# Memory keys split over the layer, token-tile order for mix, xo and router, and a rewritten norm chain

**Profile.** One profiled execution on the slowest core, in us unless ns is written; L12 is line 12 of the kernel. 1 busy time (PEld: TensorE's weight loads), 2 busy tenths in 40 slices (PEclk: granted clock), 3 DMA queues, 4 the chain that ended last, 5 costly groups with the idle time before them and its releaser, 6 DMA issues.

```text
span 1748.3 us, 20830 instructions
## 1 busy us (share of the span) xinstructions
PE 1631.3 (93%) x7908; PEld 888.5 (51%) x7909; DVE 420.4 (24%) x858; ACT 282.4 (16%) x550; POOL 80.1 (5%) x124
## 2 busy tenths in 40 slices
PE   6999999989999999989889999999899999999996
PEld 4878677564333333333367885865633333333332
DVE  2141211042222222222222312111522222222223
ACT  1031011021111111111121310110311111111111
POOL 2000011040000000000010000200300000000000
PEclk8999999999999999999989999999999999999998
DMA  9164343448999999999870734434599999999995
GB/s 298 60 258 175 125 164 127 145 164 337 409 409 409 409 409 409 410 410 410 333 282 1 293 140 168 145 128 166 192 359 409 409 409 409 410 410 409 409 410 232
DMA packets 157587, 509.65 MB, mean 292 GB/s; under 512 B 12768, under 2 KB 16960, under 8 KB 157008
## 3 DMA queue, kind: packets, MB, share of 16 engines
q1 hardware_dynamic: 152576, 508.59, 75.2%
q10 hardware_dynamic: 4720, 0.02, 0.2%
q0 software_dynamic: 224, 0.12, 0.0%
HBM read 507.64 MB, written 1.05 MB: 291 GB/s over the span
## 4 chain that ended last, share of the span: by engine, by line
PE 59%; SPq 29%; DMA 5%; issue 3%; DVE 2%; ACT 1%; DVEq 0%; ACTq 0%; POOL 0%; POOLq 0%
PE work L678 38%; SPq L502 29%; PE work L976 9%; PE work L1006 5%; DMA arena<-in_w_up 4%; PE work L894 2%; PE moe_sum L937 2%; PE moe_sum L882 1%; PE work L704 1%; PE moe_sum L929 0%; PE work L772 0%; DMA par_all<-in_w_conv 0%; DMA ring<-in_w_in 0%; PE work L993 0%; PE work L793 0%
## 5 line engine op out<-in xcount | busy, mean ns | idle before, releaser
L678 PE MATMUL work<-XT,ring 128*128 128x256 f32 x1280 | 278.2, 379 | 1.1 <-DVE arena L1426 1.1
L976 PE MATMUL work<-ring,arena 128*64 128x512 f32 x1152 | 260.0, 597 | 16.2 <-DMA ring<-in_w_up 12.9
L678 PEld LDWEIGHTS work<-XT,ring 128*128 128x128 f32 x1280 | 242.7, 190 | 35.7 <-DVE arena L1426 1.9
L1006 PE MATMUL work<-ring,hidden 128*64 128x512 f32 x768 | 175.4, 599 | 1.0 <-DVE hidden L1620 1.0
L976 PEld LDWEIGHTS work<-ring,arena 128*64 128x64 f32 x1152 | 77.7, 136 | 169.8 <-issue 139.9
L678 PE MATMUL work<-ring,arena 128*128 128x512 f32 (+1 forms) x336 | 140.6, 579 | 8.3 <-DVE arena L1469 3.4
L1627 DVE TENSOR_TENSOR out_lo<-work,out_hi 128x512 fp32r<-128x512 f32 x128 | 88.5, 692 | 231.1 <-ACT out_hi L1214 231.1
L1616 DVE SCALAR_TENSOR_TENSOR hidden<-hidden,slot_gate,work 128x256 f32<-128x256 f32 x64 | 30.8, 481 | 440.9 <-ACT hidden L1210 440.9
L1214 ACT CAST out_hi<-work 128x512 fp32r<-128x512 f32 x128 | 75.1, 587 | 212.5 <-PE work L1006 212.5
L1210 ACT ACTIVATE hidden<-work 128x256 f32<-128x256 f32 x64 | 24.6, 385 | 514.7 <-PE work L976 514.7
L678 PEld LDWEIGHTS work<-ring,arena 128*128 128x128 f32 x336 | 63.3, 190 | 82.7 <-issue 72.9
(11 more groups left out here) (218 smaller groups left out, 1438.6 us busy)
## 6 DMA issues: line engine op xcount, KB each, us to landing
ring<-in_w_gate SPq DMA_DIRECT2D x96, 1024.0 KB, 16.5
ring<-in_w_up SPq DMA_DIRECT2D x96, 1024.0 KB, 18.7
ring<-in_w_down SPq DMA_DIRECT2D x96, 1024.0 KB, 17.0
arena<-in_w_gate SPq DMA_DIRECT2D x32, 1024.0 KB, 16.3
arena<-in_w_up SPq DMA_DIRECT2D x32, 1024.0 KB, 18.3
arena<-in_w_down SPq DMA_DIRECT2D x32, 1024.0 KB, 17.2
ring<-in_w_in SPq DMA_DIRECT2D x28, 1024.0 KB, 13.1
ring<-in_w_mix_out SPq DMA_DIRECT2D x8, 1024.0 KB, 12.5
```

What stands on the lines that cost most here:

```text
L678: mm = pe.matmul(dst, a, b, start=(k == 0), stop=(k == len(pairs) - 1))
L976: mm = pe.matmul(work[0][rows, :], xg[b][c][:, k * P + e * TT * SLOTS:k * P + (e + 1) * TT * SLOTS], wgu[:, :, e, c % (KC // 2), :], start ...
L1006: mm = pe.matmul(w[rows, :], hidT[:, c, rows], wd[:, e, c, half * BANK:(half + 1) * BANK], start=(c == 0), stop=(c == 1))
```

**Timings so far.**

| | before |
|---|---|
| median of 3 runs | 1751.42 us (1749.9 to 1751.66) |
| profiled execution, own time | 1750.09 us |
| its span | 1748.3 us |
| PE busy | 1631.3 us (93%) |
| PE weight loads busy | 888.5 us (51%) |
| DVE / ACT / POOL busy | 420.4 / 282.4 / 80.1 us |
| read from HBM | 507.64 MB, 291 GB/s over the span |
| mean granted TensorE clock | 0.988 |

**Task.**

```python
def reference(x, mem, ...):
    for l in range(2):
        mix = parallel_mixer(x, ...)          # short convolution branch + latent attention, gated,
                                              #   (sigmoid(g_a)*y_a + sigmoid(g_b)*y_b) @ w_mix_out
        x = layer_norm(ALPHA * x + mix, ln1_g, ln1_b)
        xat = memory_cross_attention(x, mem, ...)   # q = x@w_xq, k = mem@w_xk, v = mem@w_xv, 4 heads,
                                              #   softmax(q k / 16) v @ w_xo; mem is the same in both layers
        x = layer_norm(ALPHA * x + xat, ln2_g, ln2_b)
        ffn = moe_ffn(x, ...)                 # router, 8 of 64 experts per token, and a shared expert
        x = layer_norm(ALPHA * x + ffn, ln3_g, ln3_b)
    return x
```

**Patch.**

1. The first half of the memory keys (`xk0`) becomes the first stage and the first load of each layer, ahead of the transposes of the tokens. The second half (`xk1`) stays between mix and `xT1`. The keys get a buffer of their own, `xg_more`.
2. `b` is computed after the `rankT` transposes instead of ahead of them.
3. mix and xo are computed for token tile 0 (both halves of the columns), then tile 1. The first mix job waits for `y` two chunks at a time instead of for all eight.
4. Transposed norms go tile by tile: a job holds four 128 x 128 blocks of one tile, and evictions have 128 columns instead of 256. The router does tile 0 ahead of the transposes of tile 1.
5. In the norms, the epsilon and the negative shift (-mean times 1/deviation) move from GpSimd to VectorE; GpSimd keeps the power. VectorE writes its half of `XN` for tile 0 before it adds tile 1. ScalarE takes `xk1` after it has normalized instead of before.
6. SyncE no longer loads x and no longer waits for the small tables before it sends for weights. ScalarE sends for x, after `mem` has landed.

```diff
-    ("xT0", 4), ("cq", 2), ("ckv", 2), ("c", 2), ("h", 2), ("b", 2), ("rankT", 3), ("uq", 4), ...
+    ("xk0", 2), ("xT0", 4), ("cq", 2), ("ckv", 2), ("c", 2), ("h", 2), ("rankT", 3), ("b", 2), ("uq", 4), ...
-    ("ya", 4), ("yb", 4), ("mix", 4), ("xk", 4), ("xT1", 4), ...
+    ("ya", 4), ("yb", 4), ("mix", 4), ("xk1", 2), ("xT1", 4), ...
...
-        xkT = view(2 * K, KC, MEM_LEN)
+        xkT = xg_more[:, :, :].rearrange("p a (b m) -> p (a b) m", b=2)
...  # SyncE
             sp.dma_start(mem_sb, m2.rearrange("(t p) d -> p t d", p=P)).then_inc(mem_loaded, 16)
-            sp.dma_start(X[:, :, :], x2.rearrange("(t p) d -> p t d", p=P)).then_inc(x_loaded, 16)
-
-            sp.wait_ge(small_loaded, SMALL_LOADS * 16)
...
-            for stage in ("mix", "xk", "xq", "xv", "xo"):
+            for stage in ("xq", "xv"):
                 last_job[stage + "0"], last_job[stage + "1"] = (stage, 1), (stage, 3)
+            for stage in ("mix", "xo"):
+                last_job[stage + "0"], last_job[stage + "1"] = (stage, 2), (stage, 3)
+            last_job["xk0"], last_job["xk1"] = ("xk0", 1), ("xk1", 1)
...  # GpSimd
-                        inverse_root(ln_rstd[:, t:t + 1], moments[:, 2 * t + 1:2 * t + 2],
-                                     LN_EPS / ALPHA ** 2 if which == 2 else LN_EPS, ln_rstd_ready)
-                        alone(pool, ln_rstd_ready, l * 6 + (2 * which + t + 1))
-                        step(pool.tensor_tensor(ln_shift[:, t:t + 1], moments[:, 2 * t:2 * t + 1],
-                                                ln_rstd[:, t:t + 1], ALU.mult))
-                        settle()
-                        pool.tensor_scalar(ln_shift[:, t:t + 1], ln_shift[:, t:t + 1], -1.0, None, ALU.mult
-                                           ).then_inc(ln_shift_ready, 1)
+                        inverse_root(ln_rstd[:, t:t + 1], moments[:, 2 * t + 1:2 * t + 2], ln_rstd_ready)
...  # TensorE
+            def norm_arrives(l, stage, tiles):
+                def arrived(k):
+                    if k % (KC // 2) == 0:
+                        for t in tiles:
+                            bank, n = job(stage, 2 * t + k * 2 // KC)
+                            if n > seen.get(bank, -1):
+                                pe.wait_ge(taken[bank], l * BANK_USES[bank] + n)
+                                seen[bank] = n
+                return arrived
...
-            def transpose_norm(l, stage, norms):
+            def transpose_norm(l, stage, norms, t):
                 for half in range(2):
-                    pe.wait_ge(norm_ready[half], l * 6 + 2 * norms + 2)
-                for i in range(4):
+                    pe.wait_ge(norm_ready[half], l * 6 + (2 * norms + t + 1))
+                for i in (2 * t, 2 * t + 1):
                     w = open_job(l, stage, i)
-                    for c in range(2):
-                        for t in range(TT):
-                            mm = pe.transpose(w[:, (c * TT + t) * P:(c * TT + t + 1) * P],
-                                              XN[:, t, 2 * i + c::KC], ident[:, :])
+                    for j in range(KC // 2):
+                        c = (i % 2) * (KC // 2) + j
+                        mm = pe.transpose(w[:, j * P:(j + 1) * P], XN[:, t, c::KC], ident[:, :])
                     close_job(mm, stage, i)
...
-                transpose_norm(l, "xT0", 0)
+                s = wait_load(uses, "xk0")
+                for i in range(2):
+                    by_feature(l, "xk0", i, memT, chunks(s, KC, BANK), i * 2 * P)
+                for t in range(TT):
+                    transpose_norm(l, "xT0", 0, t)
...
-                pe.wait_ge(y_ready, l * 4 + 4)
+                def y_arrives(c):
+                    if c % 2 == 0:
+                        pe.wait_ge(y_ready, l * 4 + (c // 2 + 1))
                 for i in range(4):
-                    s = wait_load(uses, f"mix{i // 2}")
-                    by_token(l, "mix", i, i % 2, yT, chunks(s, KC, BANK), BANK)
-                for i in range(4):
-                    s = wait_load(uses, f"xk{i // 2}")
-                    by_feature(l, "xk", i, memT, chunks(s, KC, BANK), (i % 2) * 2 * P)
-                transpose_norm(l, "xT1", 1)
+                    s = wait_load(uses, f"mix{i % 2}")
+                    by_token(l, "mix", i, i // 2, yT, chunks(s, KC, BANK), BANK, arrived=y_arrives if i == 0 else None)
+                s = wait_load(uses, "xk1")
+                for i in range(2):
+                    by_feature(l, "xk1", i, memT, chunks(s, KC, BANK), i * 2 * P)
+                for t in range(TT):
+                    transpose_norm(l, "xT1", 1, t)
...
-                    s = wait_load(uses, f"xo{i // 2}")
-                    by_token(l, "xo", i, i % 2, xoT, chunks(s, KC, BANK), BANK)
-                transpose_norm(l, "xT2", 2)
+                    s = wait_load(uses, f"xo{i % 2}")
+                    by_token(l, "xo", i, i // 2, xoT, chunks(s, KC, BANK), BANK)
                 s = wait_load(uses, "down_router")
-                w = open_job(l, "router")
                 for t in range(TT):
+                    transpose_norm(l, "xT2", 2, t)
+                    if t == 0:
+                        w = open_job(l, "router")
                     mm = accumulate(w[:, t * P:(t + 1) * P], [...], norm_arrives(l, "xT2", (t,)))
...  # ScalarE
+            act.wait_ge(mem_loaded, 16)
+            act.dma_start(X[:, :, :], x2.rearrange("(t p) d -> p t d", p=P)).then_inc(x_loaded, 16)
...
+                take_xk(l, 0)
                 norm_transposed(l, "xT0", 2)
...
-                for i in range(4):
-                    w = wait_filled(act, l, "xk", i)
-                    take(act.copy(xkT[:, 2 * i:2 * i + 2, :], w[:, :].rearrange("p (m t) -> p m t", m=2)), l, "xk", i)
                 normalize(l, 0)
+                take_xk(l, 1)
                 norm_transposed(l, "xT1", 0)
...  # VectorE
+                def shift(t):
+                    dve.wait_ge(ln_rstd_ready, l * 6 + (2 * which + t + 1))
+                    dve.scalar_tensor_tensor(out=ln_shift[:, t:t + 1], in0=moments[:, 2 * t:2 * t + 1], scalar=-1.0,
+                                             in1=ln_rstd[:, t:t + 1], op0=ALU.mult, op1=ALU.mult
+                                             ).then_inc(ln_shift_ready, 1)
+                for t in range(TT):
+                    for half in range(2):
+                        cols = slice(half * BANK, (half + 1) * BANK)
+                        if stage:
+                            w = wait_filled(dve, l, stage, 2 * t + half)
+                            take(dve.scalar_tensor_tensor(out=X[:, t, cols], ...), l, stage, 2 * t + half)
+                            settle()
+                        step(dve.bn_stats(...))
+                    settle()
+                    step(dve.bn_aggr(moments[:, 2 * t:2 * t + 2], stats[:, t, :]))
+                    settle()
+                    tell(dve.tensor_scalar(moments[:, 2 * t + 1:2 * t + 2], moments[:, 2 * t + 1:2 * t + 2],
+                                           LN_EPS if stage else LN_EPS / ALPHA ** 2, None, ALU.add), moments_ready,
+                         l * 6 + (2 * which + t + 1))
                     if stage:
+                        shift(t)
                         tell(dve.tensor_scalar(XN[:, t, BANK:], X[:, t, BANK:], ...), norm_ready[1], ...)
```

More of the change, by code:

```diff
@@ L90, in job @@
     return n % WORK, SETUP_USES + n // WORK + 1
-LOADS = ["cq", "ckv_uv", "c", "h", "b", "uq_uk", "ga0", "ga1", "gb0", "gb1", "conv_out", "attn_out",
-         "mix0", "mix1", "xk0", "xk1", "xq0", "xq1", "xv0", "xv1", "xo0", "xo1", "shared", "down_router"]
+LOADS = ["xk0", "cq", "ckv_uv", "c", "h", "b", "uq_uk", "ga0", "ga1", "gb0", "gb1", "conv_out", "attn_out",
+         "mix0", "mix1", "xk1", "xq0", "xq1", "xv0", "xv1", "xo0", "xo1", "shared", "down_router"]
 DENSE_USES = len(LOADS) // RING
@@ L385, in _ @@
         def _(sp):
-            x2, m2 = x.rearrange("o s d -> (o s) d"), mem.rearrange("o s d -> (o s) d")
+            m2 = mem.rearrange("o s d -> (o s) d")
             sp.dma_start(mem_sb, m2.rearrange("(t p) d -> p t d", p=P)).then_inc(mem_loaded, 16)
-            sp.dma_start(X[:, :, :], x2.rearrange("(t p) d -> p t d", p=P)).then_inc(x_loaded, 16)
-            sp.wait_ge(small_loaded, SMALL_LOADS * 16)
             sp.wait_ge(consts_ready, 1)
@@ L574, in _, with inverse_root @@
             pool.sem_inc(ln_applied, 1)
-            def inverse_root(dst, src, eps, ready):
-                step(pool.tensor_scalar(dst, src, eps, None, ALU.add))
-                settle()
-                pool.tensor_tensor(dst, dst, minus_half[:, :], ALU.pow).then_inc(ready, 1)
+            def inverse_root(dst, src, ready):
+                pool.tensor_tensor(dst, src, minus_half[:, :], ALU.pow).then_inc(ready, 1)
             with pool.Fori(0, DEPTH) as l:
@@ L584, in _ @@
                     alone(pool, squares_ready, l * 4 + (i + 1))
```

(124 more changed lines are left out.)

**Effect.** The kernel needs nearly the same time, 0.47% less.

| | before | after |
|---|---|---|
| median of 5 runs | 1751.66 us | 1744.53 us (1742.72 to 1744.92) |
| ratio, 95% interval | | 0.9953 (0.9943 to 0.9964) |
| profiled execution, own time | 1750.09 us | 1744.53 us |
| its span | 1748.3 us | 1742.7 us |
| PE busy | 1631.3 us | 1631.6 us |

The kernel is faster by 7.1 us at the median, 5.6 us between the two profiled spans (the execution of before that was profiled lies 1.6 us under its median); the forecast was 20 us. TensorE's busy time did not move, so all of it is waiting.

The account below looks back on a forecast made before the run. TensorE was taken to pace the dense stages and transfers the expert stages, with only waiting removable. Gains of 6 + 3 + 6.4 + 4.4 + 0.2 = 20 us took 1751.4 to 1731.4 us, range 1723 to 1741.

Parts of the forecast that it names:

- the start: First projection, at 20.86 us after 4.9 us waiting for weights: weights come early, x later and beside them; 3 us gained.
- the norms: The two norms after mix and xo cost 13.9 us in four waits; 4.4 us of that counted as gain.
- the layer boundary: Half the memory keys, worth 7.0 us, fills TensorE's 7.4 us wait for normalized tokens; 1 us given back, 6 counted.
- mix waits in steps, b behind rankT: Matmul behind y no longer waits for the last quarter (3.4 us), b covers rankT's evictions (3.0 us): 6.4 us, all.
- norms after mix: Wait after mix goes nearly whole, but 128-column evictions of both tiles are then waited for; part of 4.4 us.
- norms after xo: Small gain after xo, part of 4.4 us: tile 0 evicted after tile 1's norm, tile 1's transposes behind tile 0's router.
- last norm: The last norm was counted as a gain of 0.2 us.
- The forecast's reason for a late start: At the layer boundary, the half's 2 MB of weights are requested only after the experts' last ones; 1 us given back.
- The price of the half: Half the memory keys, 32 matmuls a layer at 0.22 us each, was put at 7.0 us.
- a gain in the dense stages moved the expert stage by as much: Expert weights stream on only once the first pair's are read, so earlier dense stages move experts equally; gains count in full.

**Why the prediction was wrong.**

The forecast was 1731.4 us (1723 to 1741), the measured median is 1744.53 us: right in direction, two thirds of the gain missing. Three terms of its sum failed: the start by 5.6 us, the norms by 6.1 and the layer boundary by 2.5. Of the edits that undid one loss each, holding the weights shortened the span by 8.1 us and the other order of the router by 5.3. Terms, from the starts of the stages in the two traces:

| term | forecast | measured |
|---|---|---|
| start of the kernel | -3 | +2.6 |
| layer boundary | -6 | -3.5 |
| mix waits in steps, b behind rankT | -6.4 | -7.0 |
| norms after mix | part of -4.4 | -1.2 |
| norms after xo | part of -4.4 | +2.9 |
| last norm | -0.2 | about 0 |
| all else | 0 | +0.6 |
| sum | -20 | -5.6 (spans) |

**What made the kernel faster** is the order of the stages and the norm chain: b behind rankT, tile order and the norm chain alone, without the split of the keys and the new loads, took 1743.46 us (ratio 0.9952, 0.9936 to 0.9969), as fast as the whole change (0.9953, 0.9943 to 0.9964). By the stage starts 7.2 us of it come from the waits for rankT and y; the two norms together gave 1.5 us back. The split of the keys and the new loads lost 2.6 us at the start and won 3.5 us at the boundary.

**Main cause of the missing gain: x came too late.** The forecast saw that x is sent for later and beside the weights, and still counted a gain of 3 us. In the changed kernel x was there at 30.9 us, the first projection started at 38.9 us instead of 20.9, and only 13.8 of these 18 us were the half of the keys done ahead of it. It is not the later send alone: with the weights behind the first half of the keys held until x had landed, x was there at 18.7 us, the projection started at 33.0 us and the kernel took 1736.55 us. Its span was 8.1 us shorter, 7.0 of them at the start, where the change would then have gained 4.4 us instead of losing 2.6. So the release of the weight loads (SyncE no longer waits for the small tables before it sends), put there to save a wait, took away more than the forecast counted. What held x up were the tables in front of it in ScalarE's queue, thousands of small packets that took turns with the weights: from 11 to 25 us that queue moved 2991 packets with only 0.04 MB, beside 2985 packets of weights, and x came behind them.

**Second: the order behind xo.** The forecast named the mechanism (in-order engines evict tile 0 after tile 1's norm, and TensorE holds tile 1's transposes behind tile 0's router) and then gave it the wrong sign: it forecast a small gain there, and the measured change is a loss of 1.7 us in the first layer and 1.2 in the second. There TensorE waited 4.2 us for tile 0's evictions and then ran the first router matmuls at a granted clock of 0.50 (3.8 us instead of 2.1). With both tiles transposed ahead of the router, and all else as changed, the kernel took 1737.41 us, and the stretch from tile 0's transposes to the shared expert 10.1 us instead of 13.4. After mix it came as the forecast described: the wait of 2.2 us for normalized tokens went, and one of 1.7 us for the evictions came; that is 1.2 us in two layers, and little of the 4.4 that both norms were to give. Working by tile is no pipeline when the eviction of tile 0 stands behind tile 1 in program order.

**Third: the boundary.** The forecast said that the half would fill the 7.4 us that TensorE waits there for normalized tokens. It filled none of it: the half begins 7.2 us behind the last expert matmul. The forecast's reason for a late start, weights sent for late, is nearly nothing: with the start of the kernel mended the half began 7.46 us behind the last expert matmul, and with its weights, besides, sent for 21.7 us ahead of that matmul's end instead of 2.1, it still began 7.05 us behind it. Its weights had landed, the norm was not yet done, and the profile shows nothing that TensorE waited for; the kernel took 1735.89 us instead of 1736.55. In all eight kernels traced the first matmul of the second layer came 7.05 to 7.6 us behind the last of the first, whether it was a transpose or a matmul of the half; in the kernel before the tokens were merely ready at about the same time (878.90 us, with the first transpose at 879.13). The 3.5 us were won behind it. TensorE had waited 2.8 us more for VectorE's evictions, and ran the transposes at half the clock (3.7 us instead of 1.9). Against that the half itself now starts at a granted clock of 0.50 and takes 16.2 us instead of 13.8.

**The price of the half was wrong.** It was put at 32 matmuls and 7.0 us; its stage has 64 records in the trace and takes 13.8 us. The row gave the time of one record, and a half is 64 records. The sum hardly suffers: a stage put into a wait of 7.4 us can save 7.4 us at most, and the forecast had counted 7.0 and given back 1. But it hid that the half is nearly twice as long as the wait that it was to fill.

**Right:** the waits for y and rankT went whole, 3.9 and 3.1 us in two layers, and a gain in the dense stages moved the expert stage by as much (-5.7 us at the second shared expert, -5.6 us at the end).

With both losses mended, weights held until x had landed and both tiles transposed ahead of the router, the kernel took 1731.15 us. That this is the forecast's number is in part luck: by the stage starts it gained 4.0 us at the start where 3 were forecast, 3.7 at the two norms (4.4), and only 3.9 at the boundary (6).

What stays open: what TensorE does in the 7.05 us. VectorE has such a stretch too as it enters the next layer (4.9 us in the changed kernel, "issue"). The Trainium skill (Runtime: NRT & Kernel Launch, Instruction fetch mechanics) says that a taken branch to a target outside the instruction window makes the engine fetch that page first. No run here isolates this. Whether wider evictions would shorten the 1.7 us wait behind the transposes after mix was not tried, nor whether x sent by SyncE ahead of the freed weights, as it was before, would do as well as holding the weights.

**What to carry to other kernels.**

Before a transfer is released early, ask which needed transfer it will run beside: here a megabyte behind thousands of small packets came 12 us later for it. A wait can have two causes that end at the same moment; the second shows only when the first is taken away, so a stage moved into an idle stretch has to be able to start there. When work is split by tile, follow each engine's program order to the last consumer.

**What the runs showed of the hardware.**

- Going from one turn of the layer loop into the next, TensorE stood still for 7.05 and 7.09 us in the two kernels in which its operands were there and the profile shows nothing that it waited for; VectorE stood still for 4.9 us in the changed kernel.
- ScalarE's queue, with 1.06 MB in about 3300 packets, needed 20 us beside SyncE's weight stream and less than 10 us with little beside it. While both queues had work, they shared by packets and not by bytes (2985 packets with 4.51 MB against 2991 with 0.04 MB).
- After such a stop TensorE's granted clock was 0.50: 16 transposes of 128 x 128 took 3.7 us there and 1.9 us at 1.00. After a wait of 4.2 us behind xo it was 0.50 as well.
